# Mixing the gate and pooling groups of the first two tiles of a streaming encoder in one list of 16 steps

## The diff under test

Instead of all gate groups and then all pooling groups, one list of 16 steps mixes both kinds and both tiles (`B` a gate group, `A` a pooling group; `tp` the prompt tile, `ts` the sample). `a_group` is cut in two: the products and sums, and `a_mean`, the mean and what follows it. `a_mean` follows the sums at once for the prompt tile and one step later for the sample; `a_finish` comes two steps after a prompt group, and one after a sample's mean; `z_group` comes one step after its gate group. The set-up that stood before the third gate group now stands before the first `z_group`. Two groups of channels swap: 3 comes before 2 in the pooling. The blocks of weights are loaded in an order that goes with it.

```diff
--- before.py
+++ after.py
@@ -444,6 +444,10 @@
                     out=tv(dst, lo, L, t.sample), in0=tv(src, lo, L, t.sample), in1=tv(src, lo - k, L - k, t.sample),
                     op=ALU.add), [ksrc], [kdst])
                 src, ksrc = dst, kdst
+            return lambda: a_mean(t, g, w, L, sl, ksl, src, ksrc, sg, ksg)
+
+        def a_mean(t, g, w, L, sl, ksl, src, ksrc, sg, ksg):
+            tg = tails[:, g, :].rearrange("p (s h) -> p s h", s=4)
             pi = take("pa", 2)
             pav = pa[pi][:, 0:t.T]
             outv = pav.rearrange("p (s l) -> p s l", s=4) if t.sample else pav
@@ -700,7 +704,7 @@
         dma("sp", lnr[:, 0:DP], lng_d.partition_broadcast(P), [], ["wo_g"], "c")
         dma("sp", lnr[:, DP:2 * DP], lnb_d.partition_broadcast(P), [], ["wo_b"], "c")
 
-        order = [C_GB, C_U, C_GB + 256, C_U + 256, C_A, C_GA, "Wp", C_A + 256, C_GA + 256]
+        order = [C_GB, C_U, C_A, C_GA, "Wp", C_GB + 256, C_U + 256, C_A + 256, C_GA + 256]
         for i in range(4):
             order += [C_RA + i * 256, C_RB + i * 256, ("Wa", i), ("Wb", i)]
         kwo = [["wo_x", "wo_h", ("wo_n", 0), ("wo_n", 1)], ["wo_g", "wo_b", "wo_c", "row0"] + [("cpt", i) for i in range(4)]]
@@ -822,7 +826,7 @@
                         carry_in(g)
                     if len(pend) == 2:
                         a_finish(*pend.pop(0))
-                    ag = a_group(t, g)
+                    ag = a_group(t, g)()
                     if len(ts) == 1 and pend:
                         a_finish(*pend.pop(0))
                     pend.append((t, ag))
@@ -843,6 +847,39 @@
             for x in gbs:
                 z_group(*x)
 
+        def stage_AB(tp, ts, early, before_z):
+
+
+            seq = [("B", tp, 0), ("B", ts, 0), ("B", tp, 1), ("A", tp, 0), ("B", ts, 1), ("A", ts, 0), ("A", tp, 1),
+                   ("B", tp, 2), ("A", ts, 1), ("B", ts, 2), ("A", tp, 3), ("B", tp, 3), ("A", ts, 3), ("B", ts, 3),
+                   ("A", tp, 2), ("A", ts, 2)]
+            zq, aq, mq = [], [], []
+            for i, (kind, t, g) in enumerate(seq):
+                if kind == "A":
+                    if t.first:
+                        carry_in(g)
+                    ag = a_group(t, g)
+                    if t.sample:
+                        mq.append((i + 1, t, ag))
+                    else:
+                        aq.append((i + 2, t, ag()))
+                else:
+                    zq.append((i + 1, t, gb_group(t, g, early)))
+                while aq and aq[0][0] <= i:
+                    a_finish(*aq.pop(0)[1:])
+                while zq and zq[0][0] <= i:
+                    if before_z is not None:
+                        before_z()
+                        before_z = None
+                    z_group(*zq.pop(0)[1:])
+                while mq and mq[0][0] <= i:
+                    mi, mt, mean = mq.pop(0)
+                    aq.append((mi + 1, mt, mean()))
+                    aq.sort(key=lambda x: x[0])
+            for _, t, gg in zq:
+                z_group(t, gg)
+            return [x[1:] for x in aq] + [(mt, mean()) for _, mt, mean in mq]
+
         def stage_M(t, nxt, nx, mid=(), at2=None):
             pks = []
 
@@ -863,8 +900,7 @@
         def load_next(t, after=()):
             return [load_x_sub(t, s, after) for s in range(t.ns)]
 
-        stage_B([t0, t1], [], early, set_up)
-        pend = stage_A([t0, t1])
+        pend = stage_AB(t0, t1, early, set_up)
         nx = load_next(tiles[2], [("Wb", 3)])
         dma("sp", fg_row[:, :], fg_d.partition_broadcast(P), [], ["fg_row"], "c")
         stage_M(t0, None, None, pend, late)
```

## The program it belongs to

```python
h = _rmsnorm(x, norm_g)
a, g_a, u, v, g_b, r_a, r_b = jnp.split(h @ w_in, idx, axis=-1)
pa = _pool_mix(a, prev, pos0)                    # trailing mean minus the row itself, 4 groups
pa = einsum('blgc,gcd->blgd', pa, w_pool) * pool_scale
y_a = (silu(g_a) * pa) @ w_a
v_hat = _layernorm(v, ln_g, ln_b)
y_b = (silu(g_b) * u * (W_s @ v_hat + b)) @ w_b  # per 128-row chunk, 4 groups
merged = sigmoid(r_a) * y_a + sigmoid(r_b) * y_b
y = _rmsnorm(x + merged @ w_o, final_g)
```

## Where the time went without the edit

| | before |
|---|---|
| median of 3 runs (lowest, highest) | 833.52 us (833.43, 834.39) |
| the profiled execution: its time, its span | 833.35 us, 831.8 us |
| TensorE (PE) busy | 801.5 us (96%) |
| VectorE (DVE) busy | 490.8 us (59%) |
| ScalarE (ACT) busy | 272.8 us (33%) |
| GpSimd (POOL) busy | 119.2 us (14%) |

### One profiled run, no edit

The page is one execution under the profiler, slowest core; times in us unless marked ns, Lnnn a source line. Parts: engine busy times, 40 slices in busy tenths (PEclk is TensorE's granted clock), DMA queues, the critical chain, the costliest instruction groups (busy, mean ns, idle before and its releaser), DMA issues.

```text
span 831.8 us, 13064 instructions; the slowest of 8 cores (829.7 to 831.8 us)
## 1 busy us (share of the span) xinstructions
PE 801.5 (96%) x4032; PEld 389.1 (47%) x4032; DVE 490.8 (59%) x801; ACT 272.8 (33%) x456; POOL 119.2 (14%) x296
## 2 busy tenths in 40 slices
PE   5899899998999999999999999999999999999996
PEld 2665446643444444444444444444444444444442
DVE  3567435676564765458555765567655856466445
ACT  3333223324333424233432423242423433242222
POOL 2461401130001101030002101120102001110001
PEclk9999999999999999999999999999999999999998
DMA  8989782753023411514041603423060502420302
GB/s 206 149 118 172 127 211 45 174 187 96 1 54 99 143 61 26 127 63 141 1 84 69 193 11 39 114 96 108 14 129 37 177 2 39 113 102 1 104 1 102
DMA packets 50950, 77.68 MB, mean 93 GB/s; under 512 B 33385, under 2 KB 33385, under 8 KB 50626
## 3 DMA queue, kind: packets, MB, share of 16 engines
q1 hardware_dynamic: 46030, 62.03, 26.6%
q0 software_dynamic: 4560, 13.76, 10.3%
q10 hardware_dynamic: 292, 1.05, 0.4%
HBM read 64.75 MB, written 18.50 MB: 100 GB/s over the span
## 4 chain that ended last, share of the span: by engine, by line
PE 79%; DVE 10%; issue 5%; DMA 2%; POOL 2%; ACT 1%; DVEq 0%; POOLq 0%; ACTq 0%
PE ps L352 63%; PE ps L544 14%; DVE tmp L443 5%; DMA xr<-xp 2%; PE ps L499 1%; POOL stats L300 1%; DVE pa L450 1%; DVE fa L468 1%; ACT junk L560 1%; PE ps L373 1%; DVE carry L461 1%; DVE xr L556 1%; DVE tmp L431 0%; DVE stats L385 0%; POOL tmp L443 0%
## 5 line engine op out<-in xcount | busy, mean ns | idle before, releaser
L352 PE MATMUL ps<-hT,Win 128*128 128x512 bf16 (+1 forms) x2304 | 492.4, 367 | 1.7 <-DVE n_buf L392 1.0
L352 PEld LDWEIGHTS ps<-hT,Win 128*128 128x128 bf16 x2304 | 224.2, 98 | 239.5 <-issue 3.4
L531 DVE TENSOR_TENSOR tmp<-ps,tmp 128x512 f32<-128x512 f32 (+1 forms) x72 | 47.6, 662 | 141.9 <-PE ps L352 133.4
L298 POOL TENSOR_SCALAR stats<-stats 128x1 f32<-128x1 f32 x103 | 21.1, 205 | 640.8 <-ACT junk L308 313.0
L544 PE MATMUL ps<-Wo,mg 128*128 128x512 bf16 x512 | 111.8, 379 | 0.0
L523 ACT ACTIVATE tmp<-ps 128x512 f32<-128x512 f32 (+1 forms) x72 | 41.3, 574 | 147.7 <-PE ps L352 146.1
L544 PEld LDWEIGHTS ps<-Wo,mg 128*128 128x128 bf16 x512 | 50.1, 98 | 60.1
L556 DVE TENSOR_TENSOR xr<-ps,xr 128x512 f32<-128x512 f32 x68 | 46.8, 689 | 46.4 <-PE ps L544 42.0
L352 PE MATMUL ps<-s_bf,Wb 128*128 128x512 bf16 x256 | 66.6, 383 | 0.0
L352 PE MATMUL ps<-fa,Wa 128*128 128x512 bf16 x256 | 66.0, 380 | 0.4 <-DVE fa L468 0.4
L526 ACT ACTIVATE tmp<-ps 128x512 f32<-128x512 f32 (+1 forms) x72 | 41.3, 573 | 64.6 <-PE ps L352 64.6
(11 more groups left out here) (99 smaller groups left out, 516.1 us busy)
## 6 DMA issues: line engine op xcount, KB each, us to landing
xr<-xp SPq DMA_DIRECT2D x63, 512.0 KB, 8.3
yp<-xr SPq DMA_DIRECT2D x32, 512.0 KB, 2.7
Win<-w_in POOLq DMA_DIRECT2D x18, 512.0 KB, 16.8
Wo<-w_o POOLq DMA_DIRECT2D x2, 1024.0 KB, 12.7
Wa<-w_a POOLq DMA_DIRECT2D x4, 256.0 KB, 32.8
Wb<-w_b POOLq DMA_DIRECT2D x4, 256.0 KB, 33.9
xr<-xs SPq DMA_DIRECT2D x2, 512.0 KB, 7.5
ys<-xr SPq DMA_DIRECT2D x2, 512.0 KB, 3.4
```

Of the source, the lines that this page charges most:

```text
L352: ins = e.matmul(out=bank[:, 0:cols_n], lhsT=l, rhs=r, start=(i == 0), stop=(i == n - 1))
L531: S.add("dve", lambda e: e.tensor_tensor(out=sa[:, 0:T], in0=ya[:, 0:T], in1=sa[:, 0:T], op=ALU.mult), [kya, ksa], [ksa])
```

## Expected

TensorE was taken to set the pace of the reordered stage: 5.7 - 1.5 = 4.2 us of waits saved plus 0.8 us of clock, 5.0 us off 833.5 us, giving 828.5 us, range 826.3 to 831.5 us.

## Timing with the edit

The kernel needs nearly the same time, 0.25% less.

| | before | after |
|---|---|---|
| median of 20 runs each | 833.98 us | 831.61 us |
| ratio, 95% interval | | 0.9975 (0.9968 to 0.9982) |
| the profiled execution: its time, its span | 833.35, 831.8 us | 831.11, 829.6 us |
| first merge product of the prompt tile, core 1 | 95.29 us | 93.39 us |

The account below looks back on a forecast made before the run.

Parts of the forecast that it names:

- That TensorE's waits set the stage, and carry through to the end: Reordered stage, about 46 to 96 us: TensorE's idle time moves everything behind it; later stages keep TensorE busy almost without gap.
- That mixing removes the waits for the prompt tile's chain: Small pooling product: other work of 1.8 to 3.6 us between chain and product removes 2.3 us of waits in three places.
- I leave 1.5 us of waits there and at the first gate groups: Last group's short chain before the merge, and first gate groups: 1.5 us of TensorE's 5.7 us of waits stay, 4.2 saved.
- Half of the lost clock, 0.8 us: Slice from 90 to 100 us, granted clock 0.83: of about 1.7 us of lost work, half, 0.8 us, is regained.
- That the delayed mean keeps VectorE from standing still: Sample's mean called one step later: VectorE no longer stands still for GpSimd's sums, 6.2 us in four waits.
- The strongest way to the other side: VectorE stands behind GpSimd's sums, buffers not yet free: 6.2 us on TensorE's path replace 4.6, giving 835.1 us; slower 0.07.
- Weights: Loads in a new order: the pooling weights move ahead with their use, and the merge's behind them should be there.

## Afterwards

### Why the prediction was wrong

The forecast was 828.5 us, the measured time 831.6 us: the direction was right, but 2.1 us were gained in place of 5.0. The main cause of the gain: with the groups mixed and the sample's mean delayed, TensorE no longer waits for the prompt tile's pooling chains (2.33 us before), and most cores reach the merge with the full clock. The main cause of its shortfall: TensorE still waits 4.50 us in the stage, where 1.5 us were allowed for. The set-up (which converts the spatial weights `WTp`) moved ahead with the list, to a point that ScalarE's queue had not yet reached, and costs a new wait of 1.34 us (2.36 us of waits there, 0.73 before); and the last sample group keeps a wait of 1.85 us because of a scratch buffer.

| kernel | TensorE's waits in the stage, core 1 | cores at the lower clock in the stage | ratio to before |
|---|---|---|---|
| before | 5.75 us | 8, at the merge | 1 |
| the change | 4.50 us | 3 at the merge, 2 at 49 us | 0.9975 |
| set-up back to its old place | 3.15 us | 1 at the merge | 0.9965 |
| own buffer for the last sample group | 3.84 us | 1 at 49 us | 0.9961 |
| both | 2.48 us | none | 0.9939 |
| the change without the delayed mean | 6.23 us | 8, at the merge | 1.0013 |

Waits and cores are those of the profiled execution; the waits are the sums of the timeline's gaps. A core that fell to 1.2 GHz at the merge took 1.7 us longer over it than one that kept 2.4 GHz. The saved waits, with nothing more on a core that falls and 1.7 us more on one that does not, bound each gain or come near it: 1.25 to 2.95 us for the change, measured 2.1; 2.6 to 4.3 with the set-up back, measured 2.9; 1.9 to 3.6 with the own buffer, measured 3.2; 5.0 with both, where no core falls, measured 5.1; and 0.5 lost without the delayed mean, where all fall, measured 1.1 lost (0.2 to 1.9).

- **That TensorE's waits set the stage, and carry through to the end:** right. From the first merge product to the end of the span core 1 took 736.0 us before and 734.3 us after; core 0 after, which fell at the merge, took 736.1 us. What differs there is the clock alone.
- **That mixing removes the waits for the prompt tile's chain:** right, 0.41 + 0.34 + 1.58 us fell to nothing.
- **Of 5.7 us of waits, "I leave 1.5 us of waits there and at the first gate groups", that is in the last group's chain and at the start:** this is the term that failed. It measured 4.50 us, 3.0 us more than allowed for: 2.36 us at the set-up and 2.14 us at the last group. The old 0.7 us at the gate groups fit into the 1.5, but for the moved set-up there was no term; the rows to look at were ScalarE's, which was still working off the normalised rows. With the set-up put back behind the third gate group alone, the 1.34 us vanish, and the kernel took 830.1 us, against 833.0 us for the kernel before beside it. At the last group, a chain was expected that runs as soon as its product is there; it waited for one of ten scratch buffers, held by VectorE. With a buffer of its own the copy starts at once and the wait falls to 1.20 us, not to nothing (829.5 us); with both edits the kernel took 828.1 us. The prediction named the buffers as a danger only for the slower side.
- **Half of the lost clock, 0.8 us:** the size came out near by luck. The saved waits are 1.25 us of the 2.1, so at most about 0.85 us, an estimate, are the clock's. But no core gains half: at the merge a core loses 1.7 us or nothing, and the time is that of the slowest core. In each of the 16 executions that the ratio of the change rests on, the slowest core was one with a mean clock of 0.990 to 0.995; with both edits, in the five of that ratio, it was one at 0.998. What a single fall costs depends on whether its core would have been the last anyhow: with the set-up back, core 6 fell and ended 1.8 us behind the next; with the own buffer, core 2 fell and ended 0.1 us behind.
- **That the delayed mean keeps VectorE from standing still:** right in part, 3.8 us of waits for GpSimd's sums in place of 6.2, and worth more than the sum showed. Without the delay VectorE waits 9.7 us, and the kernel is slower than before (834.0 against 833.0 us): the new order alone is no gain here. The strongest way to the other side, VectorE behind GpSimd's sums, the scratch buffers not yet free, and the kernel at 835.1 us or 1.002 of before, is close to what that run shows, at 1.0013: ScalarE stands idle 4.40 us before the copy into the last group's scratch buffer, in place of 2.68.
- **Weights:** right in that TensorE waits for none of them in the stage. But their new order costs some 0.3 us: GpSimd issues a longer load between the statistics of the normalised rows (0.82 us in place of 0.60), ScalarE starts those rows 0.3 us later, and TensorE's wait for ScalarE's SiLU grows from 0.73 to 1.02 us. The traces of four cores show this alike; no run puts the old order back.
- **Open:** what the delayed mean is worth once the last group has its own buffer, and what the swap of the channel groups 2 and 3 does. No run separates them.

### What to carry to other kernels

When a change reorders a stage, list what else moves with the list: a set-up, a first use, a set of conversions; and look at the queue of the engine that has to deliver it at its new time, however idle that engine is on average. Pair a delayed second half with a look at the buffers handed out in turn: the next group's first copy can wait for the half that was delayed. The time is that of the slowest core, so a clock loss that some cores still have counts as far as it makes one of them the last: with one of the two waits mended one core still fell, with both none did.

### What the hardware showed that was not expected

- Operations of VectorE took longer beside GpSimd's. With the last sample group in a buffer of its own, VectorE's 16-column product beside a sum of GpSimd took 0.62 us and ended with that sum (88.97 and 88.94 us), against 0.17 us in the changed kernel; the 256-column product that began 0.02 us after a GpSimd operation of 1.26 us took 1.52 us, against 0.42 us. It goes the other way round too: in the changed kernel a 64-column copy of GpSimd that began 0.11 us after that 256-column product took 0.41 us, against 0.24 us. The Trainium skill, page "SBUF — State Buffer", section "Who interferes with whom", says that VectorE and GpSimd share a port pair that is an exclusive lock, that a VectorE operation with two SBUF inputs contends there with a GpSimd operation that reads SBUF, and that the order of issue decides which one blocks; the trace agrees: an operation that waits for the other's end and then takes its usual time would need 0.76, 1.66 and 0.55 us (an estimate from these rows), and 0.62, 1.52 and 0.41 us were measured. So starting GpSimd's chain about 2 us earlier gave TensorE only 0.65 us.
- The clock is lost or kept core by core at the same gaps. In the changed kernel, behind waits of 1.86 and 0.29 us, cores 0, 2 and 7 fell from 2.4 to 1.2 GHz and cores 1, 4 and 6 did not; behind 1.02 and 1.34 us core 3 fell, and behind 0.56 and 1.33 us core 5, while cores 0, 1, 4, 6 and 7 kept their clock behind the same two waits as core 3. With both edits, where the gaps of the stage are 1.03, 1.20 and 0.29 us at most, none fell; behind 3.7 us, without the delayed mean, all eight did.
